# First loads in one queue by need, value weights in thirds of columns, rotary tables behind the first norms, latent banks out of the rotation

### Which function is being tuned?

```python
h = rms_norm(x, g_attn_norm[l])            # x: (4, 4096, 2048) float32
proj = h @ w_in[l]                         # 2048 -> 512+256+64+1024+1024+1024+8
q_lat, kv_lat, k_rope, fq, fk, fv, f_logit = jnp.split(proj, split_idx, axis=-1)
q = rms_norm(q_lat, g_q_lat[l]) @ w_uq[l]        # MLA heads, low rank
kv = rms_norm(kv_lat, g_kv_lat[l]) @ w_ukv[l]
q_pe, k_pe = apply_rope(q_pe, cos, sin), apply_rope(k_rope, cos, sin)
log_f = log_sigmoid(f_logit + b_forget[l])       # FoX heads, decay c = cumsum(log_f)
mixed = concat(rms_norm(o_mla), rms_norm(o_fox))
x = x + mixed @ w_out[l]
x = x + (silu(h2 @ w_gate[l]) * (h2 @ w_up[l])) @ w_down[l]
```

### What was edited?

The x of tiles 0 and 1 gets eight buffers, six of them in space that later holds the query weights, and is loaded by the weights' own queue: x of tile 0, the first third of the value weights, x of tile 1, the other thirds, the latent weights, the key weights; the query weights come after the rotary tables. Value units are split by thirds of columns and go first in each tile; the latents come behind them, followed by keys. The rotary tables are computed behind the norm of tile 1. Latent banks are held out of the rotation until the third key (or query) unit. The squares are made in place and added pairwise on VectorE, so that one ones-matmul per quarter tile is left of four. The side units of `weave` run before a main unit instead of behind it, with loads and vector work a step or two ahead of their matmuls. The last tile's units and the loads for attention are cut at another place.

```diff
+        def rope_tables():
+            tb0 = off_fq
...
+            for q in range(4):
+                dma("act", pos_i[q * 32:(q + 1) * 32, :], pos_d[q * 1024:(q + 1) * 1024].partition_broadcast(32), [], [(k_pi, q)], "pos")
+            tcopy("dve", pos_f, pos_i, [(k_pi, q) for q in range(4)], [k_pf])
...
+            act(sinT, t1, AF.Sin, [k_t1, k_hpib], [k_sin], bias=hpib, scale=-1.0)
...
+        x0_load(0)
+        dma("pool", wvf[:, 0], w_vf[0], [], [(k_wvf, 0)], "wvf0")
+        x0_load(1)
+        for j in range(1, 3):
+            dma("pool", wvf[:, j], w_vf[j], [], [(k_wvf, j)], "wvf%d" % j)
         for i in range(4):
             dma("pool", wkl[:, i * 4:(i + 1) * 4], w_kl[:, i * 4:(i + 1) * 4], [], [(k_wkl, i)], "wkl%d" % i)
...
         def nbank():
+            while bkc_[0] % 7 in held:
+                bkc_[0] += 1
             b = bkc_[0] % 7
...
         def prep_vec(t, c):
...
-            act(sq[:, r].rearrange("p a b -> p (a b)"), xs[:, r].rearrange("p a b -> p (a b)"), AF.Square, [(k_xs, r)], [(k_sq, r)])
...
+            xf = xv.rearrange("p a b -> p (a b)")
+            act(xf, xf, AF.Square, [kx], [kx])
+            x2 = xv.rearrange("p (a b) c -> p a b c", a=2)
+            tt("dve", x2[:, 0], x2[:, 0], x2[:, 1], ALU.add, [kx], [kx])
+            tt("dve", sq[:, r, 0], xv[:, 0], xv[:, 1], ALU.add, [kx], [(k_sq, r)])
...
-            for kk in range(4):
-                mm(banks[7][:, 0:512], onesb, sq[:, r, kk], c == 0 and kk == 0, c == 3 and kk == 3, [k_onesb, (k_sq, r)], [BK[7]])
+            mm(banks[7], onesb, sq[:, r, 0], c == 0, c == 3, [k_onesb, (k_sq, r)], [BK[7]])
...
         def lat_mm(t, w, kws, nch):
...
+                if ch < nch - (nch % 2):
+                    held.add(b)
...
-        def u_V(t, blk):
+        def u_V(t, blk, j):
...
+            b = nbank()
             for k in range(16):
+                mm(banks[b][:, 0:344], hT[:, s, k, blk * 128:(blk + 1) * 128], wvf[:, j, k], k == 0, k == 15, [(k_hT, s, k), (k_wvf, j)], [BK[b]])
...
+            dma("sp", VF[n * 128:(n + 1) * 128, j * 344:j * 344 + w], vst[:, v, 0:w], [(k_vst, v)], [("VF", n, j)], "vst%d" % v)
...
+        def kq_units(t):
+            st = {}
+            u = [lambda: st.__setitem__("kl", u_kl(t)), lambda: u_K(t, 0), lambda: u_kln(t, st["kl"])]
+            u += [lambda: u_K(t, 1), lambda: (u_K(t, 2), held.clear())]
+            u += [lambda h=h: u_K(t, h) for h in range(3, 8)]
+            return u
...
         def tile_units(t):
...
-            u = [lambda: st.__setitem__("kl", u_kl(t)), lambda: u_V(t, 0), lambda: u_kln(t, st["kl"])]
...
+            u = [lambda b=b, j=j: u_V(t, b, j) for b in range(4) for j in range(3)]
+            return u + kq_units(t) + (own_units(t) if t % 2 == 0 else [])
...
+            return [both((prep_load, (t, 0)), (prep_load, (t, 1))),
+                    both((prep_vec, (t, 0)), (prep_load, (t, 2))),
+                    both((prep_vec, (t, 1)), (prep_load, (t, 3)), (prep_pe, (t, 0))),
...
+        prep_first(0)
+        for b in range(4):
+            u_V(0, b, 0)
+        prep_first(1)
+        rope_tables()
+        k_wql, wql = A.at("wql2", [16, 512], BF16, off_ql)
+        k_wfq, wfq = A.at("wfq2", [8, 16, 128], BF16, off_fq)
+        dma("pool", wql, w_ql, [], [k_wql], "wql")
         for h in range(8):
-            u_K(0, h)
-            u_K(1, h)
...
+            dma("pool", wfq[:, h], w_fq[h], [], [(k_wfq, h)], "wfq%d" % h)
+        for b in range(4):
+            u_V(1, b, 0)
+        for j in range(1, 3):
+            for t in range(2):
+                for b in range(4):
+                    u_V(t, b, j)
...
         lu = tile_units(NT - 1)
-        for f in lu[:6]:
+        for f in lu[:16]:
             f()
...
-        lu[6]()
-        lu[7]()
         c_chain1()
-        for f in lu[8:]:
+        for f in lu[16:]:
             f()
```

More of the change, by code:

```diff
@@ L226, in build_program @@
     pos_d = din("pos", [S], I32)
-    w_vf = din("w_vf", [128, 16, 1032])
+    w_vf = din("w_vf", [3, 128, 16, 344])
     w_kl = din("w_kl", [128, 16, 384])
@@ L372, in build_program @@
         p1_mark = A.mark()
[L373 to L403, removed]
         k_wkl, wkl = A.alloc("wkl", [16, 384], BF16)
@@ L406, in build_program @@
         off_kl = A.live[-1][1]
-        k_wvf, wvf = A.alloc("wvf", [16, 1032], BF16)
+        k_wvf, wvf = A.alloc("wvf", [3, 16 * 344], BF16)
+        wvf = wvf.rearrange("p a (k c) -> p a k c", k=16)
         k_wql, wql = A.alloc("wql", [16, 512], BF16)
@@ L421, in build_program @@
         k_rnat, rnat = A.alloc("rnat", [2, 4], F32)
-        k_vst, vst = A.alloc("vst", [2, 1024], BF16)
+        k_vst, vst = A.alloc("vst", [4, 512], BF16)
         k_kst, kst = A.alloc("kst", [4, 512], BF16)
@@ L428, in build_program @@
         off_fac = A.live[-3][1]
+        def rope_tables():
+            tb0 = off_fq
+            k_pi, pos_i = A.at("pos_i", [1024], I32, tb0)
+            k_pf, pos_f = A.at("pos_f", [1024], F32, tb0 + 4096)
+            k_t1, t1 = A.at("t1", [1024], F32, tb0 + 8192)
+            k_kk, kk_ = A.at("kk", [1024], F32, tb0 + 12288)
+            k_cos, cosT = A.at("cosT", [1024], F32, tb0 + 16384)
+            k_sin, sinT = A.at("sinT", [1024], F32, tb0 + 20480)
+            for q in range(4):
+                dma("act", pos_i[q * 32:(q + 1) * 32, :], pos_d[q * 1024:(q + 1) * 1024].partition_broadcast(32), [], [(k_pi, q)], "pos")
+            MAGIC = 12582912.0
+            C1 = 6.28125
+            C2 = 2 * PI - 6.28125
+            tcopy("dve", pos_f, pos_i, [(k_pi, q) for q in range(4)], [k_pf])
+            ts("dve", pos_f, pos_f, invf, None, ALU.mult, None, [k_pf, k_if], [k_pf])
+            ts("dve", t1, pos_f, 1.0 / (2 * PI), MAGIC, ALU.mult, ALU.add, [k_pf], [k_t1])
+            ts("dve", kk_, t1, -MAGIC, None, ALU.add, None, [k_t1], [k_kk])
+            stt("dve", t1, kk_, -C1, pos_f, ALU.mult, ALU.add, [k_kk, k_pf], [k_t1])
+            stt("dve", pos_f, kk_, -C2, t1, ALU.mult, ALU.add, [k_kk, k_t1], [k_pf])
+            ts("dve", pos_f, pos_f, -3.1415925, 3.1415925, ALU.max, ALU.min, [k_pf], [k_pf])
+            stt("dve", t1, pos_f, -1.0, pos_f, ALU.mult, ALU.max, [k_pf], [k_t1])
+            act(cosT, t1, AF.Sin, [k_t1, k_hpib], [k_cos], bias=hpib, scale=-1.0)
+            ts("dve", kk_, t1, -PI / 2, None, ALU.add, None, [k_t1], [k_kk])
+            stt("dve", t1, kk_, -1.0, kk_, ALU.mult, ALU.max, [k_kk], [k_t1])
+            act(sinT, t1, AF.Sin, [k_t1, k_hpib], [k_sin], bias=hpib, scale=-1.0)
+            act(kk_, pos_f, AF.Sign, [k_pf], [k_kk])
+            tt("dve", sinT, sinT, kk_, ALU.mult, [k_sin, k_kk], [k_sin])
+            ts("dve", t1, sinT, -1.0, None, ALU.mult, None, [k_sin], [k_t1])
+            for ri, (tl, kt) in enumerate(((cosT, k_cos), (sinT, k_sin), (t1, k_t1))):
+                for q in range(4):
+                    dma("act", ROPE[ri][:, q * 1024:(q + 1) * 1024], tl[q * 32:(q + 1) * 32, :], [kt], [("ROPE", ri, q)], "rope")
@@ new lines, in build_program, with x0_load @@
+        rope_keys = [("ROPE", ri, q) for ri in range(3) for q in range(4)]
+        xst = []
+        for c in range(4):
+            xst.append(A.at("xst%d" % c, [4, 512], F32, off_fq + 8192 * c))
+        for c in range(2):
+            xst.append((("xs", c), xs[:, c]))
+        for c in range(2):
+            xst.append(A.at("xst%d" % (4 + c), [4, 512], F32, off_ql + 8192 * c))
+        xst[4] = ((k_xs, 0), xs[:, 0])
+        xst[5] = ((k_xs, 1), xs[:, 1])
+        def x0_load(t):
+            for c in range(4):
+                k_, t_ = xst[4 * t + c]
+                dma("pool", t_, xT[t][:, c * 4:(c + 1) * 4], [], [k_], "xst%d" % (4 * t + c))
@@ L430, in build_program @@
+        x0_load(0)
[3 more added lines that the diff above has]
+            dma("pool", wvf[:, j], w_vf[j], [], [(k_wvf, j)], "wvf%d" % j)
         for i in range(4):
             dma("pool", wkl[:, i * 4:(i + 1) * 4], w_kl[:, i * 4:(i + 1) * 4], [], [(k_wkl, i)], "wkl%d" % i)
-        for i in range(4):
-            dma("pool", wvf[:, i * 4:(i + 1) * 4], w_vf[:, i * 4:(i + 1) * 4], [], [(k_wvf, i)], "wvf%d" % i)
         for h in range(8):
@@ L435, in build_program @@
             dma("pool", wfk[:, h], w_fk[h], [], [(k_wfk, h)], "wfk%d" % h)
-        dma("pool", wql, w_ql, [], [k_wql], "wql")
-        for h in range(8):
-            dma("pool", wfq[:, h], w_fq[h], [], [(k_wfq, h)], "wfq%d" % h)
         bkc_ = [0]
+        held = set()
         def nbank():
+            while bkc_[0] % 7 in held:
+                bkc_[0] += 1
             b = bkc_[0] % 7
@@ L448, in slot_of, with xbuf @@
             return t if t < 2 else (t - 1) % 2
+        def xbuf(t, c):
+            if t < 2:
+                return xst[4 * t + c]
+            r = c % 2
+            return (k_xs, r), xs[:, r]
         def prep_load(t, c):
-            r = (t * 4 + c) % 2
-            dma("sp", xs[:, r], xT[t][:, c * 4:(c + 1) * 4], [], [(k_xs, r)], "xs%d" % r)
+            k_, t_ = xbuf(t, c)
```

(91 more changed lines are left out.)

### What did one profiled run look like?

The page is one execution under the profiler, slowest core; times in us unless marked ns, Lnnn a source line. Parts: engine busy times, 40 slices in busy tenths (PEclk is TensorE's granted clock), DMA queues, the critical chain, the costliest instruction groups (busy, mean ns, idle before and its releaser), DMA issues.

```text
span 4332.8 us, 58633 instructions; the slowest of 8 cores (4264.8 to 4332.8 us)
## 1 busy us (share of the span) xinstructions
PE 3838.7 (89%) x20837; PEld 1864.1 (43%) x21222; DVE 1460.0 (34%) x2419; ACT 989.1 (23%) x1468; POOL 407.8 (9%) x505
## 2 busy tenths in 40 slices
PE   1897999995878788888899999999999999999998
PEld 0443444442444444555544443444344443443343
DVE  2112222223444443443466133322334133223323
ACT  1101111112655555666522100000002000000002
POOL 1000000002010011111000111111111111111110
PEclk9887999997999888999999999999999999999999
DMA  9312222225132235522147985576558965676562
GB/s 203 69 38 65 74 71 74 83 62 156 57 108 74 74 103 116 105 63 64 63 172 193 190 92 59 68 82 78 65 64 159 192 73 61 75 79 77 59 71 95
DMA packets 499354, 403.97 MB, mean 93 GB/s; under 512 B 396144, under 2 KB 448112, under 8 KB 485416
## 3 DMA queue, kind: packets, MB, share of 16 engines
q0 software_dynamic: 405936, 223.97, 37.8%
q1 hardware_dynamic: 91504, 174.10, 12.2%
q10 hardware_dynamic: 1632, 2.13, 0.2%
HBM read 469.83 MB, written 96.67 MB: 131 GB/s over the span
## 4 chain that ended last, share of the span: by engine, by line
PE 74%; DVE 12%; issue 5%; DMA 5%; ACT 3%; DVEq 0%; ACTq 0%; POOL 0%; SPq 0%; POOLq 0%
PE bank L290 74%; DVE arena L314 8%; ACT arena L303 3%; DVE arena L311 2%; DMA arena<-xT 2%; DVE arena L322 1%; DMA arena<-w_up 1%; DMA arena<-w_gate 1%; DMA arena<-pos 1%; DMA arena<-c_ones 1%; PE bank L293 1%; DVEq L134 0%; DVE arena L325 0%; DVE bank L314 0%; ACTq L287 0%
## 5 line engine op out<-in xcount | busy, mean ns | idle before, releaser
L290 PE MATMUL bank<-arena 128*128 128x512 bf16 (+6 forms) x20323 | 3813.2, 343 | 477.5 <-ACT arena L303 191.4
L290 PEld LDWEIGHTS bank<-arena 128*128 128x128 bf16 (+1 forms) x20708 | 1833.4, 100 | 2447.4 <-issue 967.4
L303 ACT ACTIVATE arena<-bank 128x1024 bf16<-128x1024 f32 (+6 forms) x784 | 517.1, 666 | 2212.0 <-PE bank L290 2087.2
L314 DVE TENSOR_TENSOR arena<-bank,arena 128x512 f32<-128x512 f32 (+3 forms) x828 | 541.3, 659 | 585.4 <-PE bank L290 550.2
L314 DVE TENSOR_TENSOR arena<-arena,bank 128x512 bf16<-128x512 f32 x176 | 121.0, 687 | 1101.1 <-PE bank L290 1095.1
L303 ACT ACTIVATE arena<-bank,arena 128x512 bf16<-128x512 f32 (+3 forms) x456 | 281.8, 665 | 494.6 <-PE bank L290 491.3
L303 ACT ACTIVATE arena<-arena 128x2048 bf16<-128x2048 f32 (+5 forms) x174 | 166.0, 955 | 419.7 <-DMA arena<-xT 180.6
L322 DVE SCALAR_TENSOR_TENSOR arena<-bank,arena 128x512 f32<-128x512 f32 (+1 forms) x224 | 159.8, 731 | 221.0 <-PE bank L290 212.6
L314 DVE TENSOR_TENSOR arena<-arena 128x512 f32<-128x512 f32 (+7 forms) x281 | 174.5, 643 | 46.1 <-ACT arena L303 21.9
L287 POOL DMA_DIRECT2D arena<-w_gate x88 | 101.4, 1153 | 778.8 <-PE bank L290 778.8
L311 DVE CAST arena<-bank 128x512 bf16<-128x512 f32 x128 | 88.3, 690 | 130.0 <-PE bank L290 125.5
(11 more groups left out here) (39 smaller groups left out, 317.5 us busy)
## 6 DMA issues: line engine op xcount, KB each, us to landing
arena<-w_gate POOLq DMA_DIRECT2D x88, 512.0 KB, 6.9
arena<-w_up POOLq DMA_DIRECT2D x88, 512.0 KB, 7.9
arena<-w_down POOLq DMA_DIRECT2D x88, 512.0 KB, 9.1
arena<-xT SPq DMA_DIRECT2D x32, 1024.0 KB, 5.8
arena<-x_own SPq DMA_DIRECT2D x16, 1024.0 KB, 5.8
s_x<-arena SPq DMA_DIRECT2D x16, 1024.0 KB, 4.8
arena<-s_x SPq DMA_DIRECT2D x16, 1024.0 KB, 20.1
out<-arena SPq DMA_DIRECT2D x16, 1024.0 KB, 4.2
```

Of the source, the lines that this page charges most:

```text
L290: return P.op("pe", lambda e: e.matmul(out, lhsT=lhsT, rhs=rhs, start=start, stop=stop), reads=reads, writes=writes)
L303: return P.op("act", lambda e: e.activation(out=out, in_=in_, func=func, **kw), reads=reads, writes=writes)
L314: return P.op(eng, lambda e: e.tensor_tensor(out=out, in0=in0, in1=in1, op=op), reads=reads, writes=writes)
```

### How fast was the old version?

| what | us |
|---|---|
| time before, median of 3 runs (4294.09 to 4302.93) | 4298.8 |
| the profiled execution's own time | 4334.41 |
| its span on the slowest core | 4332.8 |

### What happened to the run time?

The edit saved 2.5% of the run time.

The changed kernel takes 0.9748 of the time before (95% interval 0.9726 to 0.977): by the 4298.8 us of before that is 4190 us, 108 us less, against 4204 us forecast; the runs behind the ratio took 4189.13 to 4191.58 us. Times of experiments are their ratios applied to 4298.8 us.

A forecast was written before the change was run, and what follows sets the result against it. Behind the start, TensorE was taken to set the pace, its own waits counting. Gains of 40 + 45 + 20 + 15 less 15 and 10 gave 95 us, so 4204 us, range 4150 to 4250.

The forecast's parts named there:

- The start: Up to about 115 us: x of tile 0 first in line, first value matmuls at about 45 us; 40 us gained.
- early gaps in the first tiles: Tiles 0 to 2: early gaps of the same kind as the later TensorE waits removed, perhaps 20 us gained.
- a new wait behind positions and tables: At the start: banks fill after 11 value units, TensorE waits until about 115 us; counted within the 40 us.
- Waits for latents' banks and for squares in tiles 2 to 6: Between 340 and 960 us: held banks and earlier side units remove about 45 of 59 us of TensorE waits.
- Fewer ones-matmuls: Each tile: ones-matmuls fall from 16 to 4, 96 in all, about 20 us, of which perhaps 15 count.
- longer VectorE work: VectorE, no place named: its work gets longer; charged 10 us together with the low clock.
- the low clock: Clock of 0.74 to 0.81 until 400 us; charged 10 us together with longer VectorE work.
- The hand-over to attention: After the last tile: its latents end behind its values, attention's first loads start later; 15 us lost.

### Why was the prediction right, and where its sum was not?

The 108 us have two main sources of equal size. Up to the first store of a query, when tiles 0 and 1 are nearly done, 51 us are gained: first loads by need, with the tables behind the norms, bring the first projection matmuls from about 122 us to 35.7, and this store from 291.5 to 240.2 us. With the old start put back alone the kernel took 0.9862 instead of 0.9748 of the time before, 49 us more. From there to the last store of queries, the stretch in which tiles 2 to 6 are worked off, the time fell by 50 us, from 594 to 544. That is 84 us gained by the order of the units and the early side units and 34 lost by the new squares: with the old squares put back alone the stretch took 510 us, and the kernel 0.9659 of the time before, 38 us less than the changed one.

- **The start, forecast 40 us, and early gaps in the first tiles, part of 20: measured 51 together.** The mechanism was right to the unit: x of tile 0 first, a new wait behind positions and tables, banks full after 11 value units. The first projections came at 35.7 us (forecast 45), the waiting was over at 107.6 us (115), and the 11 units done by then are worth 26 us of matmuls (32), since behind the wait 208 value matmuls took 31.8 us, 0.15 us each at a granted clock of 0.96, where 0.18 was read from a core granted 0.78 to 0.81. So at 107.6 us the kernel is where the one before was at about 148: 40 us, as forecast, because these errors cancel (an estimate from these rows). The other 11 us are the early gaps: before, TensorE waited 11.1 us for latents' banks ahead of the first store of a query; in the changed kernel no such wait is left on this core (core 0, before):

```profile
PE bank L290 <- DVE arena L322: 11.1, 3, 5.5
```

  Before, x on a queue of its own took up to 19 us a quarter tile while the weights ran. That is as the Trainium skill has it, in DMA: Bandwidth & Descriptors, section Issuing engines are not separate DMA queues: transfers started by ScalarE, SyncE or GpSimd "ultimately run on the same 16 DMA engines and interleave"; the trace agrees, with 18.94 us for a chunk in the crowd against a median of 5.8.

- **Waits for latents' banks and for squares in tiles 2 to 6, forecast 45 us away of 59: measured 84 in the stretch.** Right in cause, too small in size. With the old squares put back, TensorE waits for nothing there and the stretch takes 510 us against 594. Besides the waits (59.2 us on core 4 before) some 22 us of busy time went away, 532.5 us at a granted clock of 0.95 against 510.0 at 1.00; the forecast had counted the waits alone. With squares and side units of before, and the new order, the stretch took 540 us; so order, one-bank value units and held banks are worth 54 us together and the early side units 30. The held banks, which the forecast named, are not what did it in the changed kernel: without them it took 0.9754 of the time before against 0.9748. What they and the one-bank units are worth by themselves when the adds are gone is open.

- **Fewer ones-matmuls, forecast 15 us gained: the step that failed.** The count was right (72 matmuls in the stretch, some 15 us of TensorE at 0.21 us), but the price was taken as longer VectorE work, in a lump of 10 us shared with the low clock. The price is what stands behind that work: the adds wait for ScalarE's square (VectorE's waits of this kind are 70.4 us against 15.1 without the adds), they hold up the ones-matmul and the writing out of latents, and they free the buffers of x later, so that the loads of x collide with the small loads of the rotary tables, for which VectorE waited up to 13.5 us. TensorE waits 39.6 us instead of 0, and it was busy only 4.6 us less. The net of this part is a loss of 34 us in the stretch, 38 in the whole time. That the new squares are the cause is shown by putting them back; how the loss divides among these three ways is read from the traces alone.

- **The hand-over to attention, forecast 15 us lost: measured 5 us gained.** TensorE's wait for the constants did grow, on core 4 from 26.7 to 31.7 us, since the last tile's latents end later; but from the last query of tile 6 to the first output of attention the kernel takes 167.6 us against 172.3, as other waits of that stretch became shorter (for the writing out of latents, L322, 31.1 us before, 23.8 after). PE's waits on core 4 there, in the changed kernel:

```profile
PE bank L290 <- DMA arena<-c_ones: 31.7, 1, 31.7
PE bank L290 <- DVE arena L322: 23.8, 2, 20.6
```

- **The low clock, charged with part of 10 us, was read from the one core of the profile.** The granted clock of 0.78 to 0.81 from 180 to 300 us stood on cores 2 and 3 of the profiled execution; the other six had 0.99 or 1.00 (and 0.85 to 0.88 from 300 to 400 us), and no core of the changed kernel fell below 0.94 there. Those two cores reached the first store of a query at 321 and 322 us, the others at 289.5 to 292.0. One of them is the slowest core of that execution, which took 36 us more than the median of the timed runs, so the two profiles' spans (4332.8 and 4187.6 us) overstate the change.

So the total, 4190 us in a range of 4150 to 4250, is near 4204 partly by luck. Against the forecast, waits and early gaps gave 30 us more (95 against 65) and the hand-over 20 more (5 gained against 15 lost); the squares gave 39 less (34 lost, against 15 gained with all of the 10 charged for VectorE and clock set against them). The start alone was as forecast. The 3 us by which the rest behind attention's first output differs are less than its spread between cores.

### What carries over to other kernels?

At a start where the loads crowd the DMA engines (share 0.95 to 1.01 here), put the first-needed operand at the head of the queue with the weights it meets, and only then the next: here some 40 us, by the estimate above, came from the order of the loads, with buffers to match, and not from loading less. Before moving work from the busiest engine to one with free time, ask what stands behind it in that engine's order and what it will wait for: two adds per quarter tile on a VectorE that was busy a third of the time cost 38 us, more than the matmuls that they saved were ever worth (96 at 0.21 us, 20 us). Look also at what stands ahead of a small load in its queue: four loads of 64 KB behind one or two of 1 MB kept VectorE waiting for 12 to 18 us. Change such parts one at a time; a gain of 108 us hid a loss of 38.

### What was not expected of the hardware?

A wait of several us costs TensorE more than its length. After each of the waits of 5.4 us and more between 246 and 719 us in the changed kernel the granted clock was 0.50 to 0.64; behind one of 3.06 us that ended at 258.6 us it was 1.00. The windows of core 4 behind the wait of 8.76 us that ended at 719 us, and in a stretch without waits, columns as above:

```profile
340.30:360.00 19.70, 19.70 (x93) 8.90 (x91) 6.87 (x11) 2.51 (x2) 0.00 (x0) 1.00 0.10 34
...
719.00:724.00 5.00, 5.00 (x12) 1.73 (x13) 1.66 (x3) 0.00 (x0) 0.00 (x0) 0.50 0.30 105
```

0.50 is the lower level, 1.2 GHz: 12 matmuls in 5.0 us, 0.42 us each, against 93 in 19.7, 0.21 each. Over the stretch the mean granted clock was 0.97 with waits and 1.00 without, which at 505 us of matmuls is about 15 us; by the busy time it is 11 us (72 matmuls less are 15.3 us, and it fell by 4.6). Both are estimates; either way it is most of what the saved ones-matmuls gave. The Trainium skill, TensorE: Matmul & The Clock Gate, Part 1, says that "the default state is throttled, and activity releases the throttle"; these rows agree.

Small stores suffer in the crowd as x did: the value stores of 86 KB had a median of 8.5 us and up to 16.9 us to landing until 150 us in the changed kernel, against a median of 2.0 us for the 256 KB value stores of before, which ran when the DMA share was 0.32 and less. ScalarE waited 37.8 us for them and VectorE 27.3; TensorE, with seven banks between, lost 0.5 us to that on core 4.
